# Attention and router on unscaled rows, and the last pieces and strips of a one-core encoder layer moved

### Which function is being tuned?

```python
def rms_norm(x, g):
    y = x * lax.rsqrt(jnp.mean(x * x, axis=-1, keepdims=True) + RMS_EPS)
    return y * g
...
h = x
h = h + short_conv_mixer(rms_norm(h, norm_mix[i]), conv_w_in[j], conv_w[j], conv_w_out[j])
h = h + memory_cross_attention(rms_norm(h, norm_xattn[i]), rms_norm(mem, norm_mem[i]), w_q, w_kv, w_o)
# in it: p = softmax((xn @ w_q) @ k.T * 256 ** -0.5), o = p @ v, return o @ w_o
h = h + expert_choice_moe(rms_norm(h, norm_ffn[i]), router, w_gate, w_up, w_down)
# in it: probs = softmax(xn @ router), each expert takes its top 256 rows xe, aff their probs
#        ye = ((silu(xe @ w_gate) * (xe @ w_up)) @ w_down) * aff, added to the rows it came from
return rms_norm(h, norm_final)
```

### Which lines change?

In the attention tiles PE transposes the residual rows themselves. The factor of the attention norm goes into the row maximum and into the scale of the exponent; the gain of the router norm goes into the split of the transposed rows, and its factor (kept as `rstd3`) into the logits. The scaled rows that the experts gather are still written by DVE; in the last tile that comes after the probabilities. In that tile the transposes stand ahead of the squares and of the factor. In the second half, pieces 6 and 7 of the final norm are taken at point 5 of the last expert instead of point 3, the adding of expert 14's rows to memory comes after all pieces, `NEXT_ROWS` is normed after the last expert, and the last two strips are multiplied for rows 0 to 127 first, then for the others, with the norm and the store following row block by row block. The diff, cut to its core:

```diff
                 take_root(1)
-                scale_rows(0, 0)
                 turned_hi(0)
                 strips.split_hi(act, 0, ATT0 + 6)
...
                                     act.activation(pr[:, hd, t, :], scores_bank(half, t)[:, hh, :], ACT.Exp,
-                                                   bias=neg_max[:, hd, t:t + 1],
+                                                   bias=neg_max[:, hd, t:t + 1], scale=rstd[:, t:t + 1],
                                                    accum_out=sums[:, hd, t:t + 1]).then_inc(exped, 1)
...
-                    half_squares(n, 1, i * 4 + 4)
-                    take_root(i * 2 + 2)
-                    if last:
-                        prime(act, primer, 3, ACT.Exp)
+                    if not last:
+                        half_squares(n, 1, i * 4 + 4)
+                        take_root(i * 2 + 2)
                     split(10)
                     split(11)
                     for k in range(KB):
                         act.wait_ge(turned, i * 24 + (2 * KB + k + 1))
-                        act.activation(q_hi[:, k, :], bank(1 - k // 4, k % 4), ACT.Copy).then_inc(n3_hi, 1)
+                        act.activation(q_hi[:, k, :], bank(k // 4 if last else 1 - k // 4, k % 4), ACT.Copy,
+                                       scale=gains[:, 3, k:k + 1]).then_inc(n3_hi, 1)
                     split(12)
+                    if last:
+                        half_squares(n, 1, i * 4 + 4)
+                        take_root(i * 2 + 2)
+                        prime(act, primer, 3, ACT.Exp)
                     if not last:
                         half_squares(1 - n, 0, i * 4 + 5)
                         split(13)
                         half_squares(1 - n, 1, i * 4 + 6)
                         take_root(i * 2 + 3)
                     act.wait_ge(routed, i + 1)
-                    act.activation(logits_t, bank(1 if last else 0, 0)[0:E, :], ACT.Copy).then_inc(logits_out, 1)
+                    act.activation(logits_t, bank(0, 0)[0:E, :], ACT.Copy).then_inc(logits_out, 1)
                     if not last:
-                        act.wait_ge(rows_free, i + 1)
-                        scale_rows(1 - n, i + 1)
                         turned_hi(i + 1)
                         split(14)
                     act.wait_ge(shifted, i + 1)
...
-                rms(Chain(dve, at_chain), 2 * TB, 1)
-                scale_rows(0)
+                rms(Chain(dve, at_chain), 2 * TB, 1, rstd)
                 turned_lo(0)
...
-                        dve.tensor_copy(r_tmp, bank(0 if last else 1, 0)[:, 0:TB * E]).then_inc(logits_read, 1)
+                        dve.tensor_tensor(rt, bank(1, 0)[:, 0:TB * E].rearrange("p (t e) -> p t e", e=E),
+                                          rstd3.unsqueeze(2).to_broadcast([P, TB, E]), ALU.mult).then_inc(
+                                              logits_read, 1)
...
-                            dve.tensor_reduce(
-                                neg_max[:, 2 * half:2 * half + 2, 2 * j:2 * j + 2].rearrange("p h t -> p t h"),
+                            part = neg_max[:, 2 * half:2 * half + 2, 2 * j:2 * j + 2]
+                            chain(dve.tensor_reduce(
+                                part.rearrange("p h t -> p t h"),
                                 bank(half)[:, 2 * j:2 * j + 2, :].rearrange("p t (h m) -> p t h m", m=MEM),
-                                axis=X, op=ALU.max, negate=True).then_inc(maxed, 1)
+                                axis=X, op=ALU.max, negate=True))
+                            dve.tensor_tensor(part, part, rstd[:, 2 * j:2 * j + 2].unsqueeze(1).to_broadcast([P, 2, 2]),
+                                              ALU.mult).then_inc(maxed, 1)
...
-                    rms(chain, i * 16 + 16, i * 2 + 2)
-                    split(10)
-                    for t in range(TB):
-                        dve.scalar_tensor_tensor(xn[:, t, :], tiles[n][:, t, :], rstd[:, t:t + 1], gain_row[:, :],
-                                                 ALU.mult, ALU.mult).then_inc(rows_vector, 1)
-                    split(11)
+
+                    def norm_rows():
+                        for t in range(TB):
+                            dve.scalar_tensor_tensor(xn[:, t, :], tiles[n][:, t, :], rstd3[:, t:t + 1], gain_row[:, :],
+                                                     ALU.mult, ALU.mult).then_inc(rows_vector, 1)
+
+                    if not last:
+                        rms(chain, i * 16 + 16, i * 2 + 2, rstd3)
+                        split(10)
+                        norm_rows()
+                        split(11)
                     if not last:
                         dve.wait_ge(at_x_loaded, i * STEP + 2 * STEP)
                         strips.done(dve, i * NS, BODY0 + 9)
                         add_half(1 - n, 0)
                     for k in range(KB):
                         dve.wait_ge(n3_hi, i * KB + (k + 1))
-                        dve.tensor_tensor(q_lo[:, k, :], bank(1 - k // 4, k % 4), q_hi[:, k, :].bitcast(F32),
-                                          ALU.subtract).then_inc(n3_lo, 1)
+                        dve.scalar_tensor_tensor(q_lo[:, k, :], bank(k // 4 if last else 1 - k // 4, k % 4),
+                                                 gains[:, 3, k:k + 1], q_hi[:, k, :].bitcast(F32),
+                                                 ALU.mult, ALU.subtract).then_inc(n3_lo, 1)
                     split(12)
                     split(13)
                     if not last:
                         strips.done(dve, i * NS, BODY0 + 11)
                         add_half(1 - n, 1)
-                        rms(chain, i * 16 + 24, i * 2 + 3)
-                        dve.wait_ge(rows_free, i + 1)
-                        scale_rows(1 - n, read_logits)
+                        rms(chain, i * 16 + 24, i * 2 + 3, rstd)
+                        read_logits()
                         turned_lo(i + 1)
                         split(14)
                     else:
+                        rms(chain, i * 16 + 16, i * 2 + 2, rstd3)
                         read_logits()
 
                     dve.wait_ge(logits_read, i + 2)
@@ -1081,14 +1082,14 @@
                 tiles_loop(pe, conv_tile)
 
 
-                def turn_rows(half, group, wait_bank=None):
+                def turn_rows(n, half, group, wait_bank=None):
 
                     for k in range(4 * half, 4 * half + 4):
                         if wait_bank is not None and k % 2 == 0:
                             wait_bank(k % 4)
                         for t in range(TB):
                             ins = pe.transpose(bank(group, k % 4)[:, t * P:(t + 1) * P],
-                                               xn[:, t, k * P:(k + 1) * P], ident[:, :])
+                                               tiles[n][:, t, k * P:(k + 1) * P], ident[:, :])
                         ins.then_inc(turned, 1)
...
 
-                    pe.wait_ge(rows_vector, i * (2 * TB - 1) + (TB - 1))
-                    pe.wait_ge(rows_scalar, i + 1)
-                    turn_rows(0, 0)
+                    pe.wait_ge(added, i * 8 + 2)
+                    turn_rows(n, 0, 0)
                     pe.wait_ge(added, i * 8 + 4)
                     pe.wait_ge(logits_read, i + 1)
-                    turn_rows(1, 1)
+                    turn_rows(n, 1, 1)
 
                     def turn_probs(half):
                         pe.wait_ge(exped, i * HEADS * TB + (8 * half + 8))
@@ -1148,30 +1148,32 @@
                     if not last:
                         pe.wait_ge(added, i * 8 + 6)
                         rows_out(base, first + 8, (act_hi, act_lo), 0, lambda kk: pe.wait_ge(v_lo_done, i * KB + (KB + kk + 1)))
-                    pe.wait_ge(added, i * 8 + 8)
-                    pe.wait_ge(rows_vector, i * (2 * TB - 1) + (2 * TB - 1))
-                    turn_rows(0, 1)
-
-                    turn_rows(1, 0, None if last else lambda k: pe.wait_ge(added, i * 8 + (9 + k // 2)))
-                    if not last:
+                    if last:
+                        pe.wait_ge(added, i * 8 + 6)
+                        turn_rows(n, 0, 0)
+                        pe.wait_ge(added, i * 8 + 8)
+                        turn_rows(n, 1, 1)
+                    else:
+                        pe.wait_ge(added, i * 8 + 8)
+                        turn_rows(n, 0, 1)
+                        turn_rows(n, 1, 0, lambda k: pe.wait_ge(added, i * 8 + (9 + k // 2)))
 
                         rows_out(base, first + 10, (act_hi, act_lo), 1, lambda t: pe.wait_ge(n3_lo, i * KB + (t + 1)))
 
 
-                    g = 1 if last else 0
                     if not last:
                         pe.wait_ge(n3_lo, i * KB + KB)
                     for k in range(KB):
                         if last:
                             pe.wait_ge(n3_lo, i * KB + (k + 1))
-                        ins = product(pe, bank(g, 0)[0:E, :], (r_hi[:, k, :], r_lo[:, k, :]),
```

(110 more changed lines are left out.)

### What did one profiled run look like?

One profiled execution on the slowest core, in us unless ns is written; L12 is line 12 of the kernel. 1 busy time (PEld: TensorE's weight loads), 2 busy tenths in 40 slices (PEclk: granted clock), 3 DMA queues, 4 the chain that ended last, 5 costly groups with the idle time before them and its releaser, 6 DMA issues. The chain is left out here.

```text
span 2536.5 us, 29715 instructions
## 1 busy us (share of the span) xinstructions
PE 2379.2 (94%) x11943; PEld 2003.5 (79%) x11943; DVE 1359.3 (54%) x1553; ACT 1022.6 (40%) x1188; POOL 201.3 (8%) x185
## 2 busy tenths in 40 slices
PE   7999999999989999999942999999999999999996
PEld 7878888887778788787832888888888888888875
DVE  5344444444335455455456566666666656666674
ACT  4532322222134344444321545454544545444553
POOL 0000000000000000000001011111111011111223
PEclk9999999999999999999975999999999999999998
DMA  7743433333332516243042366666666666666795
GB/s 255 252 166 100 150 116 133 116 133 115 135 116 107 192 51 250 82 150 117 17 142 83 134 218 215 214 215 215 215 197 204 211 215 212 218 215 215 236 349 178
DMA packets 266416, 434.75 MB, mean 171 GB/s; under 512 B 15120, under 2 KB 146224, under 8 KB 266336
## 3 DMA queue, kind: packets, MB, share of 16 engines
q1 hardware_dynamic: 235712, 345.59, 40.5%
q0 software_dynamic: 23200, 87.41, 10.7%
q10 hardware_dynamic: 7424, 0.61, 0.3%
HBM read 373.66 MB, written 59.92 MB: 171 GB/s over the span
## 5 line engine op out<-in xcount | busy, mean ns | idle before, releaser
L90 DVE TENSOR_TENSOR w_lo<-w_raw,w_hi 128x2048 fp32r<-128x2048 f32 x300 | 687.3, 2292 | 645.7 <-ACT w_hi L85 644.1
L85 ACT ACTIVATE w_hi<-w_raw 128x2048 fp32r<-128x2048 f32 x300 | 574.3, 1915 | 694.4 <-PE ps L199 596.5
L1753 PE MATMUL ps<-act_lo,w_hi 128*128 128x512 f32 x1024 | 365.3, 401 | 8.0 <-DVE w_lo L90 5.9
L1753 PE MATMUL ps<-act_hi,w_hi 128*128 128x512 f32 x1024 | 363.8, 400 | 5.7 <-DVE act_hi L1598 2.7
L197 PE MATMUL ps<-w_hi,q_hi 128*128 128x512 f32 x800 | 314.1, 393 | 5.9 <-DVE vin L1613 3.1
L199 PE MATMUL ps<-w_hi,q_lo 128*128 128x512 f32 x800 | 311.5, 389 | 0.0
L198 PE MATMUL ps<-w_lo,q_hi 128*128 128x512 f32 x800 | 311.3, 389 | 0.0
L1754 PE MATMUL ps<-act_lo,w_lo 128*128 128x256 f32 x1024 | 288.6, 282 | 0.0
L1754 PE MATMUL ps<-act_hi,w_lo 128*128 128x256 f32 x1024 | 287.9, 281 | 0.0
L1753 PEld LDWEIGHTS ps<-act_lo,w_hi 128*128 128x128 f32 x1024 | 193.6, 189 | 59.6 <-DVE w_lo L90 6.2
L1753 PEld LDWEIGHTS ps<-act_hi,w_hi 128*128 128x128 f32 x1024 | 193.1, 189 | 56.8 <-issue 7.3
(11 more groups left out here) (247 smaller groups left out, 3061.5 us busy)
## 6 DMA issues: line engine op xcount, KB each, us to landing
w_raw<-in_moe_w_gate SPq DMA_DIRECT2D x64, 1024.0 KB, 5.0
w_raw<-in_moe_w_up SPq DMA_DIRECT2D x64, 1024.0 KB, 4.9
w_raw<-in_moe_w_down SPq DMA_DIRECT2D x64, 1024.0 KB, 5.1
w_raw<-in_conv_w_in SPq DMA_DIRECT2D x48, 1024.0 KB, 5.2
w_raw<-in_conv_w_out SPq DMA_DIRECT2D x16, 1024.0 KB, 11.3
w_raw<-query_by_keys SPq DMA_DIRECT2D x16, 1024.0 KB, 6.4
w_raw<-values_by_output SPq DMA_DIRECT2D x16, 1024.0 KB, 5.0
h<-in_x SPq DMA_DIRECT2D x6, 2048.0 KB, 10.2
```

The lines of the kernel that those rows point to most:

```text
L85: act.activation(self.hi[split], self.raw[raw], ACT.Copy).then_inc(self.hi_done, 1)
L90: dve.tensor_tensor(self.lo[split], self.raw[raw], self.hi[split].bitcast(F32), ALU.subtract).then_inc(self.lo_vector, 1)
L1753: pe.matmul(o, hi[:, k, c], xt[n][:, k, :], start=k == 0, stop=False)
```

### What were the times without the change?

| what | before |
|---|---|
| median of 3 runs | 2531.71 us (2527.92 to 2531.89) |
| the profiled execution | 2538.18 us, its span 2536.5 us |
| PE busy | 2379.2 us, 94% of the span |
| DVE busy | 1359.3 us, 54% |
| ACT busy | 1022.6 us, 40% |
| POOL busy | 201.3 us, 8% |
| chain of work that ended last | PE 38%, DVE 4%, issue 2%, ACT 2%, DMA 2%, POOL 1% |

### What was expected?

PE was taken to bound the kernel (94% busy). The terms summed as -7 -7.5 +2 +3 = -9.5 us on 2531.7, so 2522 us, with a range of 2513 to 2531 us.

### What happened to the run time?

Change in run time: -0.39%.

| | before | changed |
|---|---|---|
| first comparison, median of 8 runs each | 2531.14 us | 2521.50 us (2519.77 to 2523.79) |
| ratio | | 0.9961, 95% interval 0.9952 to 0.9970 |
| second comparison, a later set on one chip, 15 and 11 runs | 2525.79 us | 2522.49 us (2520.75 to 2524.45) |
| ratio | | 0.9984, 95% interval 0.9975 to 0.9993 |
| span of the profiled execution, first comparison | 2536.5 us | 2518.1 us |

The changed kernel is faster in both, by 9.6 and by 3.3 us. Its own median differs by 1.0 us between the two sets, that of the kernel before by 5.4 us.

What follows compares the result with a forecast made beforehand.

Steps and rivals of the forecast that it cites:

- Transposing raw rows during the wait for the norm's factor, 7 us less at the first tile: Transition into the first attention tile: PE transposes raw rows during its 7.79 us of idle time; 7 us less.
- 2.5 us less at each of the three later transitions, 7.5 us in all: Later attention transitions: 1.24 us of idle time and a quarter of the 5.24 us of transposes go; 7.5 us less.
- The last tile: the probabilities 10 us earlier, but the meeting of the engines 2 us later: Last attention tile: idle time of 10.56 us nearly all leaves the probabilities' path, but the rows' late store delays the meeting 2 us.
- The wait for a strip goes and about the same wait comes back ahead of the down product: Last expert: the 5.91 us strip wait goes; DVE's norm of two pieces at point 5 brings about the same wait back.
- The last store about 3 us later: Block's end: adding expert 14's rows, gathers and the norm of NEXT_ROWS come later on POOL; last store about 3 us later.

Runs made afterwards that it cites:

- the first half of the change alone: Kernel before with only raw-row transposes for attention and router, factors applied to results, last tile's rows normed after the probabilities: 2519.29 us against 2528.69 us, ratio 0.9962.
- the second half alone: Kernel before with only pieces 6 and 7 at point 5, later adding of expert 14's rows, last two strips by row block: 2533.40 us against 2528.69 us.

### Why was the prediction right, and where it was not?

The main cause of the measured outcome is that PE, the busiest engine, no longer waits for scaled rows when it goes into an attention tile. With the first half of the change alone the kernel took 9.4 us less than before (2519.29 against 2528.69 us); with the second half alone it took 4.7 us more (2533.40 us). The whole change was forecast at 2522 us, 9.5 us less than before, and measured 2521.5 us, and 2522.5 us in a second set. That this is so close to the forecast is in part luck: at the places that the forecast names, the first pair of traces shows 7.6 and 5.5 us less and 1.9 and 4.2 us more, 7.0 us less in all and not 9.5.

**Transposing raw rows during the wait for the norm's factor, 7 us less at the first tile.** Right: the wait of 7.79 us and the transposes of 6.44 us behind it became transposes of 1.91 and 1.97 us with waits of 0.70 and 2.02 us, and PE reached its first product 7.6 us sooner. A part of this was not in the forecast: the transposes are 2.6 us shorter because the clock no longer falls ahead of them (the granted clock was 0.57 of full speed from 732.5 to 739 us before, and 1.00 from 723 to 731 us now). In another trace of the kernel before they took 5.02 us, and there the gain at this place is 6.1 us.

**2.5 us less at each of the three later transitions, 7.5 us in all.** The mechanism was right, the size too large; this is the term that was mis-sized. From the transposes of the router's logits to the first product PE took 3.8 us each time in the changed kernel, and before 6.6, 5.1 and 5.1 us: 5.5 us less in all. The transposes only shrank, from 5.24 to 3.71 us, in the one transition where they had run at a low clock. From 883 to 891 us the granted clock averaged 0.79, which is part at 1.2 and part at 2.4 GHz, and just ahead PE had waited twice, 0.77 and 1.24 us. Behind the same two waits the transposes took 3.72 us in the other transitions, and in another trace of the same kernel in this transition too, so these waits alone do not bring the clock down each time. "TensorE: Matmul & The Clock Gate" in the Trainium skill ("Part 1: The HAM clock gate") says that the half-rate clock is the default and that activity releases it; the trace agrees as far as it goes, with 1.00 from 876 to 883 us, while PE was busy for 6.7 of 7 us, and a lower one behind the two waits. The forecast took the row of one transition for all three.

**The last tile: the probabilities 10 us earlier, but the meeting of the engines 2 us later, since the norm and store of the rows now come last.** Right in the number. Counted from the start of the last attention product (1280.90 us before, 1266.99 us now), the meeting ended after 27.3 us before and after 29.2 us now, 1.9 us more, while the probabilities were ready 12.7 us sooner. In another trace of the kernel before it is 25.6 us, as the transposes there took 5.01 instead of 6.64 us, and the difference is then 3.5 us. That the store has to end before all engines meet holds, but not only through the wait that the code has. With that wait alone taken out, the meeting still ended 1.6 us after the landing, held by POOL's closing DRAIN, which took 8.2 us instead of 2.4 us. With the same store issued by SP instead of POOL, and no wait for it, the meeting ended 1 us after the issue, and the kernel took 2512.96 us, 9.5 us less than the changed kernel on the same chip. So the change leaves nearly all of its gain in the last tile at this meeting.

**The wait for a strip goes and about the same wait comes back ahead of the down product.** Right: 5.91 us for the strip before; 6.87 us for DVE's sums after, with two norms (2.48 us each), their waits for POOL and a strip's split in front of them. The clock falls in the new wait as well: 0.50 granted from 2474 to 2480 us, that is 1.2 GHz.

**The last store about 3 us later, because the adding of expert 14's rows and the gathers come later.** Right in kind, and a little small. From the start of the last expert to the end it took 118.1 us before (2418.4 to 2536.5) and 122.3 us with the change (2395.8 to 2518.1), 4.2 us more. Over all traces it is 118.1 to 120.8 us in the four with the old second half and 122.3 to 124.8 us in the five with the new one. The second half alone cost 4.7 us. With the adding put back to its old place in the changed kernel, this stretch took 115.1 us and the kernel 2517.6 us. So the late adding is what costs; by this one trace the rest of the second half is worth about 3 us (118.1 less 115.1), which no median shows by itself.

**What the forecast did not know** is how far the kernel before moves: 2531.1, 2528.7 and 2525.8 us in three sets, the last two of them on different chips, and from 2525.9 to 2532.0 us within the middle one, so the gain was 9.6 us in one comparison and 3.3 us in another. Part of it is the clock behind PE's long waits: the transposes behind them took 6.44 and 6.64 us in one trace and 5.02 and 5.01 us in another, and the change takes these waits away. Another part is the loop of experts: a turn takes 68.6 or 69.4 us, with 0.3 us of waiting of PE in either and at a full clock, and three executions of the kernel before had 13, 4 and 1 turns of the slower kind, while two of the changed kernel had 1 and none, and one with the first half of the change alone had 4. In the first two traces this makes 12 x 0.86 = 10.3 us of the 18.4 us between them, and it is not the change's. Whether it also explains the medians was not shown, as they have no traces; and what switches a turn from one kind to the other stays open. By stages, the first pair of traces shows 12 us less at the meeting and 4 us more in the tail. Of the 12 us, PE had 0.7 already ahead of the first attention tile (723.64 against 724.30 us), which the change does not explain. Over all traces the meeting lies at 1304.3 to 1308.2 us in the four without the first half of the change, and at 1295.8 to 1298.8 us in the four that have it with the store as in the change.

### What carries over to other kernels?

Work taken off the path ahead of a meeting of all engines was here only worth what the last transfer ahead of that meeting allowed: when a product is moved behind the critical result, look at where its store is issued and from which engine. A transfer issued by POOL held the meeting for its 7 us, the same transfer from SP did not. And when background work is moved away from one wait of the busiest engine, look for the next place where that engine needs the same helper: here a norm of two pieces went from in front of a strip's split to in front of the sums, for the same 6 to 7 us.

### What was not expected of the hardware?

- The block's end waited for POOL's outstanding transfer without a wait in the code: POOL's closing DRAIN took 8.2 us, and the meeting ended at 1295.4 us, 1.6 us after the landing of a store that no engine waited for. Where that store had landed first, the same DRAIN took 2.4 us. The block's end did not wait so for a store of SP (meeting at 1286.2 us, landing 7.9 us after the issue at 1285.2 us).
- The clock behind a wait can differ between executions of one kernel: behind the same wait of 7.79 us the same 32 transposes took 6.44 us in one trace and 5.02 us in another.
- The same turn of a loop takes 68.6 or 69.4 us at a granted clock of 1.00 and with 0.3 us of waiting in either. What differs is the spacing of the pairs of gate and up products (L1753 and L1754): spread over the 128 pairs of a turn, 0.86 us is 7 ns each. The down products keep their spacing. The two kinds occur in one execution, and no run here shows the cause.
